# Own step lists for each engine at the change from feed-forward to embedding, gates written in place, and embedding weights read from a bf16 copy in DRAM

## What was changed

- `EMBED_PE`, `EMBED_ACT` and `EMBED_DVE` replace the shared pace counter during the first 16 embedding blocks. A number is an embedding block. `f`, `r`, `s`, `q`, `p`, `h`, `e` with a tile's number are the steps of the norm chain: transposition, first 1/rms, square with scaling of the lower half, sum of the squares, residual add, scaling of the upper half, eviction.
- In blocks 0 to 11 the projections use 6 PSUM banks, and the transpositions the 2 others.
- For column blocks 0 to 2 the sigmoid is written at the place where the scaled result will lie (m2), and product and gain work there in place; before, two staging tiles were used in turn.
- During the pairs 3, 9, 15 and 21 GpSimd's queue copies one column block of the embedding weights each from float32 in DRAM to bf16 in DRAM (w_pleb). The loads into SBUF then come from w_pleb on SyncE's queue, between the returns of the residual tiles, without a cast.
- At the end, the last block's product comes before the last step of tile 5.

```diff
-FD_ONE = {0: 0, 3: 1, 6: 2, 9: 3, 12: 4, 14: 5, 16: 6, 18: 7, 20: 8}
-FD_TWO = {1: 0, 4: 1, 8: 2, 10: 3, 13: 4, 15: 5, 17: 6, 19: 7, 21: 8, 23: 9}
+FD_ONE = {0: 0, 3: 1, 6: 2, 9: 3, 12: 4, 14: 5}
+FD_TWO = {1: 0, 4: 1, 8: 2, 10: 3, 13: 4, 15: 5}
+
+
+
+EMBED_PE = "0 f4 1 2 f5 3 4 f6 5 6 f7 7 8 9 10 11 12 13 14 15".split()
+EMBED_ACT = "r6 r7 s5 0 s6 1 2 s7 3 4 5 6 7 8 9 10 11 12 13 14 15".split()
+EMBED_DVE = "q6 q7 p6 h5 e4 p7 0 h6 e5 1 2 h7 3 e6 4 5 e7 6 7 8 9 10 11 12 13 14 15".split()
...
+    w_pleb = nc.dram_tensor("w_pleb", [4, 128, 9216], BF16, kind="Internal").ap()
...
+    def embedded(m, i, s):
+
+        return m2[i][:, s * 512:(s + 1) * 512] if s < 3 else sgs[m % 4]
...
+        if name[0] == "ple":
+            return ld_ple[name[1:]], n
...
-        heads, other, dense, little, every, low = Turn([0, 1, 2, 3]), Turn([4, 5, 6, 7]), Turn([0, 1, 2]), Turn([3, 4, 5, 6, 7]), Turn(list(range(8))), Turn([0, 1, 2, 3])
+        heads, other, dense, little, every, low, flips, side = Turn([0, 1, 2, 3]), Turn([4, 5, 6, 7]), Turn([0, 1, 2]), Turn([3, 4, 5, 6, 7]), Turn(list(range(8))), Turn([0, 1, 2, 3]), Turn([0, 1]), Turn([2, 3, 4, 5, 6, 7])
...
-        def embed(i, s):
-            n = s * 8 + i
-            bp = fill(every, ("ep", n), emul, n)
-            bg = fill(every, ("eg", n), egate, n, "in")
+        def embed(m, i, s):
+            n, turn = s * 8 + i, side if m < 12 else every
+            bp = fill(turn, ("ep", n), emul, n)
+            bg = fill(turn, ("eg", n), egate, n, "in")
...
-        for i, s in PLE_FIRST:
-            embed(i, s)
-            fd_step()
+        for word in EMBED_PE:
+            if word[0] == "f":
+                post_flip("post2", flips, int(word[1]), xn2)
+            else:
+                embed(int(word), *PLE_FIRST[int(word)])
         for s in (2, 3):
             for i in range(8):
-                embed(i, s)
-
+                embed(s * 8 + i, i, s)
...
-            out = sgs[m % (4 if s == 3 else 2)]
+            out = embedded(m, i, s)
             w.wait_ge(mm, "eg", n, PLE_PARTS[s][1][0])
-            if 2 <= m < 26:
-                w.wait_ge(egain, m - 2)
-                w.wait_ge(esq, m - 2)
-            elif m >= 28:
+            if m >= 28:
...
-        for m, (i, s) in enumerate(PLE_FIRST):
-            embed_gate(m, i, s, False)
-            if m > 0:
-                embed_square(m - 1)
-            fd_step()
-        for i in range(8):
-            embed_gate(16 + i, i, 2, True)
-            embed_square(15 + i)
+        squared = 0
+        for word in EMBED_ACT + [str(m) for m in range(16, 24)]:
+            if word[0] == "r":
+                post_rstd("post2", int(word[1]))
+            elif word[0] == "s":
+                post_stat("post2", int(word[1]), X, xn2)
+            else:
+                m = int(word)
+                embed_gate(m, *blocks[m], m >= 16)
+                for _ in range(2):
+                    if m >= 5 and squared <= m - 2:
+                        embed_square(squared)
+                        squared += 1
+        embed_square(22)
...
+        def post_evict(stage, i, gi, out):
+            for half in range(2):
+                w.wait_ge(mm, stage, i, half)
+                norm_evict(bank(stage, i, half), half, gi, out, pev, stage, i, half)
+
+        def post_add(stage, j, came, parts):
+            w.wait_ge(prs, stage, "rs", j)
+            w.wait_ge(*came)
+            for o, m, r in parts:
+                v.scalar_tensor_tensor(out=o, in0=m, scalar=rpost[:, j:j + 1], in1=r, op0=ALU.mult, op1=ALU.add).then_inc(padd.sem, padd.up(stage, j))
+
+        def post_high(stage, i, whole, xn_s):
+            w.wait_ge(pn, stage, "rs", i)
+            v.tensor_scalar(out=xn_s[i % 2][:, 1024:2048], in0=whole[i][:, 1024:2048], scalar1=stats[:, i, 2:3], scalar2=None,
+                            op0=ALU.mult).then_inc(phi.sem, phi.up(stage, i))
...
+        def ff_add(j):
+            post_add("post2", j, (ld_X[j], 0), [(X[j][:, 0:1536], m2[j], X[j][:, 0:1536]), (X[j][:, 1536:2048], tl[j], X[j][:, 1536:2048])])
...
-        for m, (i, s) in enumerate(PLE_FIRST):
-            embed_mul(m, i, s)
-            fd_step()
+        for word in EMBED_DVE:
+            if word[0] == "q":
+                post_one("post2", int(word[1]), fsq)
+            elif word[0] == "p":
+                ff_add(int(word[1]))
+            elif word[0] == "h":
+                post_high("post2", int(word[1]), X, xn2)
+            elif word[0] == "e":
+                post_evict("post2", int(word[1]), 2, hT3[int(word[1])])
+            else:
+                embed_mul(int(word), *PLE_FIRST[int(word)])
...
             embed_mul(24 + i, i, 3)
             if i > 1:
                 finish(i - 2, 0, 2048, i - 2)
+        embed_mul(31, 7, 3)
         finish(5, 0, 2048, 5)
-        embed_mul(31, 7, 3)
...
+        def embed_weights(s, a):
+
+            lo, hi, _, older = PLAN["ple", s, a]
+            for key in used_up(older):
+                w.wait_ge(mm, *key)
+            w.wait_ge(cast_ple[s], 0)
+            fl, n = loaded(("ple", s, a))
+            sp.dma_start(out=at(RING_LO + lo, hi - lo, BF16), in_=w_pleb[s][:, a * 512:a * 512 + (hi - lo) // 2]).then_inc(fl.sem, fl.up(n, by=16))
+
...
         back(2)
         w.wait_ge(mm, "fd", 3, 1, 7)
         back(3)
+        embed_weights(0, 0)
         w.wait_ge(mm, "fd", 3, 2, 7)
         back(4)
         back(5)
+        embed_weights(0, 10)
         w.wait_ge(mm, "fd", 3, 3, 7)
         back(6)
         back(7)
+        embed_weights(1, 0)
+        embed_weights(1, 7)
         w.wait_ge(fev, 3, 7)
         gain(2, 3)
+        for s in (2, 3):
+            for a, _ in PLE_PARTS[s]:
+                embed_weights(s, a)
...
             if n + 3 < PAIRS:
                 load(("ffs", n + 3), w_ffu[7 + n])
+                if n % 6 == 3 and n < 24:
+                    s = n // 6
+                    g.dma_start(out=w_pleb[s], in_=w_ple[s], max_dma_last_dim=8192).then_inc(cast_ple[s].sem, cast_ple[s].up(0, by=16))
...
-        for s in range(2):
-            for a, b in PLE_PARTS[s]:
-                load(("ple", s, a), w_ple[s][:, a * 512:b * 512])
         blocks = PLE_FIRST + [(i, s) for s in (2, 3) for i in range(8)]
 
         def embed_gain(m):
             i, s = blocks[m]
-            src = sgs[m % (4 if s == 3 else 2)]
-            out = m2[i][:, s * 512:(s + 1) * 512] if s < 3 else src
-            w.wait_ge(emul, s * 8 + i)
+            e = embedded(m, i, s)
+            w.wait_ge(esq, m)
             w.wait_ge(ld_g[s], 2)
-            if s == 3:
-                w.wait_ge(esq, m)
-            g.tensor_tensor(out=out, in0=src, in1=gbs[s], op=ALU.mult).then_inc(egain.sem, egain.up(m))
+            g.tensor_tensor(out=e, in0=e, in1=gbs[s], op=ALU.mult).then_inc(egain.sem, egain.up(m))
...
-            if (i, s) == (7, 0) or (i, s) == (7, 1):
-                for a, b in PLE_PARTS[s + 2]:
-                    load(("ple", s + 2, a), w_ple[s + 2][:, a * 512:b * 512])
```

More of the change, by code:

```diff
@@ L287, in one_pass @@
     ld_mix = flag("ld_mix")
+    ld_ple = {(s, a): flag(f"ld_ple{s}_{a}") for s in range(4) for a, _ in PLE_PARTS[s]}
+    cast_ple = [flag(f"cast_ple{s}") for s in range(4)]
     ld_xs = [flag(f"ld_xs{j}") for j in range(3)]
@@ L361, in slot_of, with used_up @@
         return st.slots[(5 * n + m) % len(st.slots)]
+    def used_up(name):
+        kind = name[0]
+        if kind in "vo":
+            return [(kind, name[1] * 8 + m) for m in range(8)] + ([("s", name[1] * 2 + 1)] if kind == "v" else [])
+        if kind == "conv":
+            return [("B", name[1] * 2 + 1)]
+        if kind in ("ga", "gb"):
+            return [("g", name[1] * 2 + (kind == "gb"), "M3")]
+        if kind == "y":
+            return [("yb", name[1] * 4 + 3)]
+        if kind == "mix":
+            return [("mx", name[1], 7)]
+        if kind == "ffu":
+            return [("fu", name[1], 1)]
+        if kind == "ffs":
+            return [("u", name[1], "M3" if name[1] < PAIRS - 1 else "M6")]
+        if kind == "fd":
+            return [("fd", name[1], name[2], 7)]
+        return [("ep", name[1] * 8 + 7)]
     where = {}
@@ L863, in square, with post_rstd @@
             a.activation(out=jk, in_=bk, func=AF.Square, accum_out=ssqp[:, i, cbk:cbk + 1]).then_inc(fl.sem, fl.up(*key))
+        def post_rstd(stage, j):
+            w.wait_ge(psum, stage, j)
+            a.activation(out=stats[:, j, 1:2], in_=stats[:, j, 0:1], func=AF.Ln, scale=1.0 / D, bias=EPS).then_inc(prs.sem, prs.up(stage, "ln", j))
+            w.wait_ge(prs, stage, "ln", j)
+            a.activation(out=rpost[:, j:j + 1], in_=stats[:, j, 1:2], func=AF.Exp, scale=-0.5).then_inc(prs.sem, prs.up(stage, "rs", j))
@@ new lines, in post_stat @@
+        def post_stat(stage, i, whole, xn_s):
+            w.wait_ge(padd, stage, i)
+            if i >= 2:
+                w.wait_ge(mm, stage, i - 2, 1)
+            st = stats[:, i, :]
```

(30 more changed lines are left out.)

## The program it belongs to

```python
# channel mixer: SwiGLU
h = rms_norm(x, g_pre_ffn)
f = (silu(h @ w_ff_gate) * (h @ w_ff_up)) @ w_ff_down
x = x + rms_norm(f, g_post_ffn)
# per-layer embedding, gated by the residual stream
h = rms_norm(x, g_pre_ple)
e = sigmoid(h @ w_ple_gate) * (p @ w_ple_proj)
x = x + rms_norm(e, g_post_ple)
```

## The kernel as it stood

| what | value |
|---|---|
| time, median of 3 runs | 1947.05 us (1946.92 to 1947.5) |
| profiled execution, its own time | 1947.41 us |
| its span on the slowest core | 1945.9 us (cores: 1938.4 to 1945.9) |
| granted clock of the cores | 0.991 to 0.993 |
| TensorE busy | 1879.8 us, 97% of the span |
| VectorE / ScalarE / GpSimd busy | 47% / 29% / 16% |
| chain that ended last | PE 92%, DMA 4%, DVE 1% |
| DMA with cast / without | 137.44 MB, 41.6% / 58.80 MB, 10.4% of 16 engines |

### One profiled run, no edit

One profiled execution on the slowest core, in us unless ns is written; L12 is line 12 of the kernel. 1 busy time (PEld: TensorE's weight loads), 2 busy tenths in 40 slices (PEclk: granted clock), 3 DMA queues, 4 the chain that ended last, 5 costly groups with the idle time before them and its releaser, 6 DMA issues.

```text
span 1945.9 us, 26979 instructions; the slowest of 8 cores (1938.4 to 1945.9 us)
## 1 busy us (share of the span) xinstructions
PE 1879.8 (97%) x9504; PEld 890.1 (46%) x9504; DVE 922.6 (47%) x1424; ACT 567.4 (29%) x1134; POOL 302.4 (16%) x305
## 2 busy tenths in 40 slices
PE   4999999999999999999999999999999999998896
PEld 3644455544444444444444444444444444444442
DVE  4835666524455455316565556556551101115416
ACT  4644544100212212115522222222220101015645
POOL 0010112000112211100022222223220000000233
PEclk9999999999999999999999999999999999999998
DMA  9840433851634474657464546436438445358154
GB/s 239 222 76 6 61 55 62 103 94 33 105 69 87 87 123 83 138 112 199 153 108 87 95 79 112 90 65 108 88 66 140 70 85 88 68 130 182 30 98 173
DMA packets 65296, 197.97 MB, mean 102 GB/s; under 512 B 18795, under 2 KB 20203, under 8 KB 59148
## 3 DMA queue, kind: packets, MB, share of 16 engines
q0 software_dynamic: 38816, 137.44, 41.6%
q1 hardware_dynamic: 26348, 58.80, 10.4%
HBM read 313.20 MB, written 16.78 MB: 170 GB/s over the span
## 4 chain that ended last, share of the span: by engine, by line
PE 92%; DMA 4%; DVE 1%; issue 1%; ACT 1%; DVEq 0%; SPq 0%; ACTq 0%; POOL 0%; POOLq 0%
PE bank L387 91%; DMA arena<-w_ple 2%; DMA arena<-x 1%; PE bank L393 1%; DMA arena<-xp 1%; DVE arena L1047 1%; DVE arena L1448 0%; ACT arena L728 0%; DVEq L1711 0%; ACT arena L877 0%; ACT arena L989 0%; PE bank L467 0%; ACT arena L987 0%; PE bank L468 0%; DVE arena L1229 0%
## 5 line engine op out<-in xcount | busy, mean ns | idle before, releaser
L387 PE MATMUL bank<-arena 128*128 128x512 bf16 (+2 forms) x8896 | 1848.9, 369 | 23.2 <-DVE arena L1047 12.8
L387 PEld LDWEIGHTS bank<-arena 128*128 128x128 bf16 (+1 forms) x8896 | 850.9, 98 | 998.8 <-issue 50.4
L1120 DVE TENSOR_TENSOR arena<-arena 128x1024 bf16<-128x1024 bf16 x280 | 191.3, 706 | 71.4 <-PE bank L387 47.6
L827 ACT ACTIVATE arena<-bank 128x512 f32<-128x512 f32 x168 | 100.2, 596 | 407.6 <-PE bank L387 401.1
L1410 DVE TENSOR_TENSOR arena<-bank,arena 128x512 f32<-128x512 f32 x32 | 22.1, 691 | 251.7 <-PE bank L387 251.5
L863 ACT ACTIVATE arena<-bank 128x512 bf16<-128x512 f32 x64 | 38.1, 595 | 351.4 <-DVE arena L1410 266.2
L1658 POOL TENSOR_TENSOR arena<-arena 128x512 f32<-128x512 f32 x56 | 71.4, 1275 | 309.7 <-ACT arena L827 309.6
L1247 DVE TENSOR_TENSOR arena<-bank,arena 128x512 f32<-128x512 f32 x56 | 38.5, 688 | 154.8 <-ACT arena L833 86.9
L1047 DVE TENSOR_TENSOR arena<-bank,arena 128x1024 bf16<-128x1024 bf16 x64 | 75.0, 1216 | 11.8 <-PE bank L393 11.8
L1661 POOL TENSOR_TENSOR arena<-arena 128x512 f32<-128x512 f32 x56 | 71.5, 1277 | 27.1 <-ACT arena L827 25.9
L1614 POOL DMA_DIRECT2D arena<-w_ffu x44 | 32.2, 731 | 242.8 <-PE bank L387 192.0
(11 more groups left out here) (116 smaller groups left out, 1029.6 us busy)
## 6 DMA issues: line engine op xcount, KB each, us to landing
arena<-w_ffu POOLq DMA_DIRECT2D x44, 1024.0 KB, 9.2
arena<-w_gate POOLq DMA_DIRECT2D x24, 1024.0 KB, 8.8
arena<-w_fd POOLq DMA_DIRECT2D x16, 1408.0 KB, 12.4
arena<-x SPq DMA_DIRECT2D x16, 1024.0 KB, 18.5
arena<-w_conv POOLq DMA_DIRECT2D x8, 1536.0 KB, 13.4
arena<-xp SPq DMA_DIRECT2D x8, 1024.0 KB, 18.2
arena<-w_mix POOLq DMA_DIRECT2D x4, 2048.0 KB, 22.3
x1s<-arena SPq DMA_DIRECT2D x8, 1024.0 KB, 6.0
```

The source lines that it names most:

```text
L387: ins = pe.matmul(out, lhsT=l, rhs=r, start=(start and j == 0), stop=(stop and j == len(pairs) - 1), skip_group_check=again)
L827: a.activation(out=out, in_=bank(st.tag, n, key)[:, :], func=AF.Copy).then_inc(prod.sem, prod.up(st.tag, n, name))
L1120: v.tensor_tensor(out=slot_of(st, n, m), in0=x, in1=y, op=op).then_inc(wsum.sem, wsum.up(st.tag, n, m))
```

## A guess before measuring

TensorE was taken to set the time over nearly the whole span. Waits of 13.8 us plus 3.1 us of clock, less 3 us left, gave 13.9 us off 1947: 1933 us, 8 in 10 between 1928 and 1942.

## Timing with the edit

Change in run time: -0.48%.

| kernel | median | ratio to before, 95% interval |
|---|---|---|
| before | 1946.9 us | 1 |
| the change | 1937.3 us | 0.9952 (0.994 to 0.9965) |

The change makes the kernel 9.6 us faster; the forecast was 13.9 us. The shortest and the longest of the eight spans now lie 12.4 us apart (7.5 us before). Columns: span and mean granted clock of each core, the kernel after.

The account below looks back on a forecast made before the run.

Parts of the forecast that it names:

- the clock: Behind the gaps between down-projection and first embedding blocks, TensorE's work below full clock would regain 3.1 us.
- the tail: At the kernel's end, the swap of steps was worth at most 1 us and wasn't counted.
- The gain in the end: Between the down-projection's last column block and the first embedding blocks, TensorE's 13.8 us of waits would shrink to 3.
- own lists and in place: In the first embedding blocks, earlier tiles, gates not waiting for buffers and free engine order would shrink 5.7 us eviction waits.
- The weights' price: For embedding weights, loads without a cast would take 3.3 us of all engines per MB instead of 6.3.
- The 3 us left: Wait left at the first embedding blocks: two adds before VectorE's first product, and banks for three blocks only; 3 us.
- the copies were free: In the up-projection, four casting copies of about 59 us of all engines were given no cost, as queues have room.
- copies that hold back the streamed weights: In the up-projection, TensorE would see 40% of the copies' 59 us, 24 us, giving 1957 us; chance of slower 0.04.

## Looking back

### Why the prediction was right in its direction and 4 us too large

The kernel went from 1946.9 to 1937.3 us; the forecast was 1933 us, with a range of 1928 to 1942 us.

**Main cause.** In the change from feed-forward to embedding each core gains 11 to 17 us (from the first transposition there to the end: median 183.6 us before, 170.4 after), and seven of the eight lose 0.2 to 7.6 us of it where the four DRAM copies run (issue of the first to the issue of the last up-projection load: 568.1 us before, 575.6 after on the core that is now slowest). With each copy cut into four pieces, that stretch was at most 569.9 us and the kernel took 1931.9 us where, on the same chip, the change took 1938.9 us and the kernel before 1946.3 us. So whole copies cost 7.0 us, and with the cost nearly gone the kernel gains 14.4 us, near the 13.9 us of the forecast. That the two agree so well is partly luck: the clock gave back less than was counted, and the tail, which wasn't counted, gave 1.3 to 1.7 us (both below).

**The gain in the end: right, and it needs both parts.** The step said that 13.8 us of TensorE's waits would shrink to 3. On the core that is slowest after they went from 13.4 to 3.2 us. Neither part does it alone. With bf16 loads and the old order the end took 178.8 us; with the lists and loads that cast, 178.5 us; with both, 170.4 us. From 183.6 us each alone takes about 5 us and both together 13: without the lists ScalarE and VectorE are late, and without the short loads the weights are, so whichever is mended first leaves the other as the limit. (The kernel with the lists and casting loads has the gates in place too; the one with bf16 loads and the old order was run with them and without, 178.7 and 178.8 us.)

**Which part of "own lists and in place": the lists.** The prediction named freed buffers and free order in one breath. Gates in place with the order of before gave 178.7 us for the end, the same as with two staging tiles, although 3.0 us of the first came from a new choice of banks (below); what gates in place give apart from that isn't separated. In place may well be needed so that the lists can run ahead, since a gate then waits for no staging tile; lists without it were not tried.

**The weights' price: right.** The casting queue took 6.3 us of all engines for each MB before; the loads without a cast were forecast at 3.3 us and took 2.8 us. The Trainium skill says in "DMA: Bandwidth & Descriptors", section "SWDGE vs HWDGE vs iDMA", that a cast during DMA has to be issued from GpSimd. This kernel agrees in so far as every casting transfer is in GpSimd's queue; the copy is what frees the late loads from that queue.

**The 3 us left: right in size, wrong in reason.** They were laid to adds ahead of the first product and to banks for three blocks. The wait is a single one of 3.0 us before the first block, for the eviction of a transposed tile (L1092). By the code, the new list of banks starts with bank 2, and banks 2 and 3 are those that tile 3's transposition has just filled; before, the first block took banks 0 and 1. The same 3.0 us stand before the first block with the old order of steps and with loads that cast, both with the new banks; with copies and bf16 loads only and the old banks the first block follows the transposition without a wait. So the change makes this wait itself. Another first bank was not tried.

**The clock: mis-sized.** 3.1 us were to come back with the gaps. A stretch of low clock stays behind the new wait: on the slowest core after, 3.92 us of work at 0.50 and 4.95 at 0.83 of full clock, which at full clock would be 2.0 and 4.1 us, a loss of 2.8 us. There TensorE's own part of the end (first transposition to TensorE's last piece in the chain of waits) fell by 10.8 us, 10.2 of it waits, so 0.6 us came back. On another core (the slowest of before) it fell by 13.3 us with 10.6 us of waits, so about 2.7 us came back there. In the tail (from that last piece to the end) the last block's product now comes before tile 5's last step. That was put at 1 us at most and not counted. The tail gave 1.7 us on the first of these cores (22.5 to 20.8) and 1.3 us on the other (22.6 to 21.3). Its median over the cores was 22.7 us before, 20.9 after, and 22.3 with copies and bf16 loads only, where that order is left out.

**The step that failed: the copies were free.** The prediction worked out 59 us of all engines for them, at the price of casting loads into SBUF, and then set their cost to nothing, since "the queues have room and weights come three pairs ahead". The size was too small: between 1030 and 1300 us the casting queue took 138 us for 22.03 MB before and 224 us for 31.53 MB after on the core that is now slowest, so the copies took 85 us, 9.0 us for each MB and about 21 us each. And both halves of the reason were taken from averages. A pair, the step of the up-projection that uses one load, lasts 12.0 us (with the copies cut into quarters, 16 pieces, one in each pair, were issued from 1035.8 to 1216.0 us) and needs one load of 1.05 MB, 6.6 us of all engines at the price of before. So one pair has about 5 us to spare, and a whole copy takes four times that. And the three pairs ahead aren't three pairs of slack: by the code a load can go out only when its place is free, and VectorE wants the weights for its sums before TensorE does. The page of the kernel after shows what came of it (KB, us from issue to landing): one copy takes 31.8 us from issue to landing, more than two and a half pairs.

```profile
w_pleb<-w_ple POOLq DMA_DIRECT2D x4, 2304.0 KB, 31.8
```

In the chain of waits on the slowest core after, loads of a kind that took 10.3 us in the median and at most 14.9 us between 1030 and 1350 us before the change hold up VectorE's sums (start, length, what):

```profile
1046.66 28.40 DMA arena<-w_ffu
...
1121.65 27.16 DMA arena<-w_ffu
...
1195.56 28.19 DMA arena<-w_ffu
...
1270.34 27.28 DMA arena<-w_ffu
```

The first load behind each of the four copies takes about 28 us instead of 10, and that core loses 7.5 us in this stretch. TensorE's waits between 1030 and 1350 us account for 5.3 of them (6.2 us, 0.9 before); the rest isn't located. The landings around the first copy follow the order of issue: the load just ahead of it at 1047.2 us, the copy at 1069.0, and the next three loads, issued at 1046.7, 1058.7 and 1070.8, at 1075.1, 1081.3 and 1088.2. So the copy had the queue for 21.8 us, and the loads behind it came 6 to 7 us apart. The Trainium skill states in the section named above that only one software context is allocated for GpSimd's transfers. This trace agrees with that, as the loads land one after the other behind the copy.

With the copies left out the stretch from the first to the last issue of up-projection loads was 566.7 to 570.0 us, with one of the four 566.5 to 571.7 us, with each cut into quarters 566.5 to 569.9 us; with whole copies it reached 575 us or more in all four profiled executions (the change twice, the kernel before with copies and bf16 loads only, and the change with the old order). A quarter, at 9.0 us for each MB, takes 5.3 us, about all that a pair has to spare; between 1150 and 1258 us the queue was then busy for 98.3% of the time, and loads landed up to 25.0 us after their issue. What the quarters remove is the long single delay: VectorE's longest wait for weights fell from 8.7 to 12.8 us on the eight cores to 5.9 to 7.2 us. In the change the core with 8.7 us shows no wait of TensorE in that stretch, and the cores with more do, so TensorE's lead over VectorE's sums covers about that much.

The prediction named the way it failed as its rival, copies that hold back the streamed weights, and priced it at 40% of 59 us, 24 us. The mechanism came true; 7.0 us is 8% of the 85 us that the copies took.

**Why the cores differ.** Before, the stretches of up-projection loads were alike to 1.7 us; after, they spread over 9.1 us, and which core has the long one changes from run to run. The four cores with 573 us or more are the four whose longest wait of VectorE for weights was over 11 us (11.2 to 12.8); on the other four it was 8.7 to 10.6 us. The program is the same on all of them. The first copies start within 4.3 us of each other on the eight cores, so a contest for memory among the cores is a possible cause, but no run here separated it.

### What to carry to other kernels

Background transfers into a queue that feeds a stream should be cut so that no load of the stream comes later than its consumers can bear; the mean load of the queue says nothing about it. Here pieces of 5.3 us, one in each step of 12.0 us, cost nearly nothing even while the queue was full, and pieces of 21 us cost 7.0 us in all. Price such a transfer from one of its own kind: loads into SBUF gave 6.3 us for each MB, the copies took 9.0. Where a gap is held by two things that end close together, as here the weights and the norm chain, judge the two remedies together: each alone showed 5 us of the end, both showed 13. When an engine's order is freed, look at which buffers or banks the first item of the new order takes, because a just-filled one becomes the next wait.

### What was not expected of the hardware

A copy from DRAM to DRAM with a cast took 31.8 us for 2.36 MB written while weight loads shared the queue. In the 60 us around the first one, core 6's casting queue spent 87.5% of the engines' time on 7.03 MB, 7.5 us for each MB, where the loads into SBUF had taken 6.3 us. Over the whole stretch of the copies their own price comes to 9.0 us for each MB on that core, and to between 7.7 and 9.7 us on the eight.

```profile
q0 software_dynamic: 1813, 7.03, 87.5%
```
